# Gated delta rule, first head: two weight splits and three fills placed earlier, and the order of three ScalarE steps

### What is the reference?

```python
p = h @ w_in                                   # projections q, k, v, z
qkv = silu(causal_depthwise_conv(p[..., :GDN_QKV], conv_w))
a = where(strict, einsum('bhnid,bhnjd->bhnij', k * beta, k) * decay, 0.0)
sol = triangular_solve(a + eye, concat([v * beta, k * beta * exp(gc)]))
u, w = sol[..., :dv], sol[..., dv:]
# scan over chunks
v_new = u_c - w_c @ state
o = qd_c @ state + qk_c @ v_new
state = state * cd_c + kd_c.T @ v_new
```

### Which lines change?

In head 0, `high(0, 1)` moves from the start of the scan to before the first keys' activation; `split(0, 3)` goes right behind `split(0, 2)`, with its `high` and both evictions of the v-side tile before the first join copies; fills 24 to 26 go ahead of the first `coupled`, and fills 6, 8 and 9 move around the first keys' products. In heads 1 to 7 `high(h, 2)` moves behind the fifth new-value copy (n = 4). In heads 0 to 6 the negated copy of w moves ahead of the next keys' activation.

```diff
@@ GpSimd
                 if peeled(h):
                     split(h, 2)
+                    split(h, 3)
...
-                if not final(h):
+                if not final(h) and not peeled(h):
                     split(h, 3)
@@ ScalarE, scan
-                    beside = {0: lambda: high(h, 1),
-                              1: lambda: evict(h, 0, 0),
-                              3: lambda: (evict(h, 0, 1), high(h, 2)),
+                    beside = {1: lambda: evict(h, 0, 0),
+                              3: lambda: evict(h, 0, 1),
+                              4: lambda: high(h, 2),
                               5: lambda: evict(h, 1, 0)}
+                    if not peeled(h):
+                        beside[0] = lambda: high(h, 1)
@@ ScalarE, prepare
                 if peeled(h):
+                    high(h, 3)
+                    evict(h, 2, 0)
+                    evict(h, 2, 1)
                     m1_copies(h, 0)
...
-                if not final(h):
+                if not final(h) and not peeled(h):
                     high(h, 3)
...
-                if not final(h):
+                if not final(h) and not peeled(h):
                     evict(h, 2, 0)
...
                     silu(vT, 3 * h + 3)
-                evict(h, 2, 1)
+                else:
+                    evict(h, 2, 1)
...
                     evict(h, 3, 0)
-                    silu(kT, 3 * h + 4)
                 act.wait_ge(s_w, h + 1)
                 act.activation(wTn[:, :, :], by_chunk(pm), ACT.Copy, scale=-1.0).then_inc(s_wn, 1)
                 if not final(h):
+                    silu(kT, 3 * h + 4)
                     key_squares(h + 1)
@@ ScalarE, before head 0
             decay_exps_of_gates()
+            high(0, 1)
             silu(kT, 1)
@@ TensorE, prepare
                 if peeled(h):
-                    fill(h, *range(16, 24))
+                    fill(h, *range(16, 27))
...
-                fill(h, 24)
+                some(24)
                 query_key_products(h)
-                fill(h, 25)
+                some(25)
                 values_by_token(h)
-                fill(h, 26, 27)
+                some(26)
+                fill(h, 27)
@@ TensorE, first_scan
-                fill(0, *range(2, 6))
+                fill(0, *range(2, 7))
                 keys_by_token(0)
-                fill(0, 6, 7)
+                fill(0, 7, 8, 9)
                 key_products(0)
-                fill(0, *range(8, 16))
+                fill(0, *range(10, 16))
```

### What does the profiler show before the change?

The page is one execution under the profiler, slowest core; times in us unless marked ns, Lnnn a source line. Parts: engine busy times, 40 slices in busy tenths (PEclk is TensorE's granted clock), DMA queues, the critical chain, the costliest instruction groups (busy, mean ns, idle before and its releaser), DMA issues. The chain is left out here.

```text
span 2621.2 us, 34541 instructions
## 1 busy us (share of the span) xinstructions
PE 2542.9 (97%) x12557; PEld 2106.5 (80%) x12557; DVE 1650.2 (63%) x1799; ACT 1190.1 (45%) x1738; POOL 1314.2 (50%) x843
## 2 busy tenths in 40 slices
PE   7899999999998999999999999999999999999998
PEld 5788888888777788888887788888877788888887
DVE  5667666777167766667328657558457767676327
ACT  6445445445443444444446434434533444444444
POOL 2443434443602687875668211111502788785767
PEclk9999999999899999999999999999999999999999
DMA  3235444334543232333766211011423223234666
GB/s 129 67 109 144 128 124 129 87 109 117 138 142 109 73 121 89 112 101 124 238 225 199 88 41 41 32 56 42 160 89 110 87 99 111 98 101 154 221 216 217
DMA packets 123391, 313.06 MB, mean 119 GB/s; under 512 B 13472, under 2 KB 27360, under 8 KB 119936
## 3 DMA queue, kind: packets, MB, share of 16 engines
q1 hardware_dynamic: 119936, 288.31, 32.5%
q0 software_dynamic: 3328, 23.07, 4.7%
HBM read 247.33 MB, written 110.13 MB: 136 GB/s over the span
## 5 line engine op out<-in xcount | busy, mean ns | idle before, releaser
L535 POOL TENSOR_TENSOR f_wlo<-f_raw,f_whi 128x512 fp32r<-128x512 f32 x154 | 268.5, 1753 | 130.6 <-ACT f_whi L618 130.6
L489 POOL TENSOR_TENSOR f_wlo<-f_raw,f_whi 128x512 fp32r<-128x512 f32 (+1 forms) x120 | 192.0, 1600 | 202.5 <-ACT f_whi L587 202.5
L920 DVE TENSOR_TENSOR f_wlo<-f_raw,f_whi 128x512 fp32r<-128x512 f32 x154 | 151.4, 994 | 173.8 <-ACT f_whi L618 173.5
L618 ACT ACTIVATE f_whi<-f_raw 128x1024 fp32r<-128x1024 f32 x154 | 162.7, 1059 | 203.7 <-PE f_value L83 102.5
L489 POOL TENSOR_TENSOR f_wlo<-f_sums,f_whi 128x512 fp32r<-128x512 f32 x144 | 193.2, 1364 | 37.2 <-ACT f_whi L587 37.2
L81 PE MATMUL f_value<-x_hi,f_whi 128*128 128x512 f32 x416 | 162.9, 392 | 3.2 <-POOL f_wlo L523 1.6
L83 PE MATMUL f_value<-x_hi,f_wlo 128*128 128x512 f32 x416 | 162.6, 391 | 0.0
L82 PE MATMUL f_value<-x_lo,f_whi 128*128 128x512 f32 x416 | 162.5, 391 | 0.0
L661 ACT ACTIVATE f_kept<-f_part 128x512 f32<-128x512 f32 x108 | 64.6, 598 | 159.5 <-PE f_part L83 153.4
L2025 POOL TENSOR_TENSOR g_wlo_first<-g_raw_first,g_whi_first 128x1024 fp32r<-128x1024 f32 x15 | 36.7, 2447 | 185.1 <-ACT g_whi_first L2118 185.1
L587 ACT ACTIVATE f_whi<-f_sums 128x512 fp32r<-128x512 f32 x144 | 85.9, 623 | 90.7 <-POOL f_sums L495 90.7
(11 more groups left out here) (568 smaller groups left out, 7825.3 us busy)
## 6 DMA issues: line engine op xcount, KB each, us to landing
f_raw<-in_ffn_w_up SPq DMA_DIRECT2D x88, 512.0 KB, 3.7
f_raw<-operands_of SPq DMA_DIRECT2D x154, 256.0 KB, 2.9
f_raw<-w_sums SPq DMA_DIRECT2D x88, 256.0 KB, 3.0
w_sums<-in_ffn_w_down POOLq DMA_DIRECT2D x28, 768.0 KB, 8.1
f_raw<-in_ffn_w_down SPq DMA_DIRECT2D x66, 256.0 KB, 4.3
operands_of<-f_hid SPq DMA_DIRECT2D x22, 512.0 KB, 2.8
w_sums<-in_ffn_w_down SPq DMA_DIRECT2D x14, 768.0 KB, 7.4
w_sums<-w_sums SPq DMA_DIRECT2D x14, 768.0 KB, 6.6
```

What stands on the lines that cost most here:

```text
L489: pool.tensor_tensor(part_of(w_lo, k), source, part_of(w_hi, k).bitcast(F32), ALU.subtract) \
L535: pool.tensor_tensor(step_part(w_lo, more_lo, d)[:, far], source[:, far], step_part(w_hi, more_hi, d)[:, far].bitcast(F32), ALU.subtract). ...
L618: act.activation(step_part(w_hi, more_hi, d)[:, :], (raw + [last_raw])[r][:, :], ACT.Copy).then_inc(s_hi, 1)
L920: dve.tensor_tensor(step_part(w_lo, more_lo, d)[:, near], source[:, near], plain32(step_part(w_hi, more_hi, d)[:, near]), ALU.subtract).th ...
```

### How fast was the old version?

| What | Value |
|---|---|
| Median of three runs | 2623.12 us (2620.84 to 2625.23) |
| Profiled execution, time and span | 2622.68 us, span 2621.2 us |
| TensorE busy | 2542.9 us, 97% of the span |
| VectorE, ScalarE, GpSimd busy | 1650.2, 1190.1, 1314.2 us |
| Head 0, TensorE waits for activated keys / copied keys / second split | 0.94 / 1.61 / 3.88 us |
| Granted TensorE clock, 64.5 to 68.5 / 68.5 to 72.5 / 76.5 to 80 us | 0.85 / 0.50 / 1.00 |
| TensorE waits on copied new values, 40 to 720 us | 3.8 us in 8 |
| TensorE waits on negated w, 40 to 720 us | 4.6 us in 7, longest 2.0 |

### Faster or slower?

New time over old: 1.0037, so close to no change.

The changed kernel takes 2630.61 us (median of 7 runs, 2629.5 to 2634.68) against 2623.12 us (7 runs): ratio 1.0037, 95% interval [1.0027, 1.0047]. It is 7.5 us slower, outside the predicted range of 2618 to 2627.5 and on the side that was given a chance of 0.08. The profiled execution took 2629.5 us, its span is 2628.0 us.

What follows compares the result with a forecast made beforehand. TensorE was taken to bound the kernel (97% busy). Head 0 at -2 to +1.5 us, with -2.2 and +2.1 us cancelling in heads 1 to 7, gave 2622.5 us, range 2618 to 2627.5.

Steps and rivals of the forecast that it cites:

- TensorE then reaches fill 16 some 8 us sooner, near 74 us.: Head 0: without the 3.88 us second-split wait, its half-clock stretch and most first-key waits, fill 16 comes 8 us sooner.
- most of the 0.94 and 1.61 us waits for the first keys: Head 0, TensorE: most of these two waits for the first keys was to go, along with the 3.88 us wait.
- The way to slower that was named: Head 0: second split slows the keys' convolution, delays the inverse, fill 16 waits longer; about 2630 us; slower 0.08.
- The wait at fill 16: Head 0: new TensorE wait of 3 to 5 us for the third split, plus about 2.5 us from half clock.
- The shorter part behind the coupled products: Head 0: the next keys' turn comes about 2 us earlier relative to the start of the coupled products.
- the three causes that were named for it: Head 0: three fills less in the chain through the joins, no v-side evictions, w no longer behind the keys' activation.
- Head 0 as a whole: All head 0 terms together: a change of -2 to +1.5 us.
- These cancel: Heads 1 to 7: -2.2 us from the new-value copy against +2.1 us from w going first.
- The term of w: Loop: with w first the keys' activation ends near 205.1; about +0.35 us in six heads, +2.1 us.
- The other term: Heads 1 to 7: new-value copy no longer behind a weight copy, 0.32 us in seven heads, -2.2 us.

### Why was the prediction wrong?

**The main cause.** Two projection fills, 8 and 9, were put ahead of the first keys' products on TensorE. Fill 8 cannot start when it comes up: it needs the second weight's split from GpSimd and a PSUM half that ScalarE empties only behind the first keys' norms. TensorE runs its list in order, so the key products stand behind that wait, and the coupling matrix, the inverse, the third weight's split and the first coupled products behind them. In the trace the key products went from 62.46 to 74.38 us although the copied keys were ready at 66.5, VectorE made the coupling matrix at 76.36 instead of 66.19, and the coupled products began at 104.00 instead of 92.99. The last link there is the third split, which stands behind the inverse's blocks on GpSimd: fill 16 started behind it at 87.29 us, and eleven fills without a break led up to 104.00. Of the 7.86 us between the copied keys and their products, 2.83 were the wait for fill 8 and 5.03 the two fills themselves, nearly all at half clock. So the order would cost something even with fill 8 ready: at the full clock the twelve matmuls, 0.23 us apart, would take an estimated 2.8 us. With the two fills alone put back the changed kernel took 2622.9 us, against 2621.8 us of the kernel before; with these two fills alone moved, the kernel before went from 2621.37 to 2628.81 us.

TensorE does the same matmuls in both kernels. Its listed waits between 40 and 140 us sum to 16.7 us instead of 11.5, and its granted clock from 46 us to the first coupled products is 0.85 instead of 0.93. So, as an estimate from these figures, some 5 us of what head 0 lost are idle time and about 3 the lower clock behind it.

**The step that failed: "TensorE then reaches fill 16 some 8 us sooner, near 74 us."** It took the move of the second split as the removal of a 3.88 us wait, and never asked what else fill 8 waits for and what now stands behind it; the move of fills 8 and 9 has no term in its sum. Fill 8 has two conditions. The split was early (it ended at 61.4 us), but the other, the eviction of the first q half, ended at 69.21 us, so fill 8 started at 69.35 instead of 68.39. That is a wait of 3.38 us where 3.88 us had been, and in a worse place: before, only fills stood behind it; now the chain of the inverse does. TensorE reached fill 16 at 84.53 us, 2.4 us later than the 82.10 of before and not 8 us sooner, and waited 2.76 us there. With the two fills put back it reached fill 16 at 79.78 us, still far from 74, since the wait for the late keys stood in the place of the one that went.

**A second slip in the same step: "most of the 0.94 and 1.61 us waits for the first keys" would go.** The wait of 0.94 us became 4.00 us. ScalarE's early rounding had no data yet: the weight load was issued on SyncE at 53.20 us, behind the store and reload of the decay rows, and ScalarE waited 8.18 us for it until 57.95. The keys' activation, whose convolution had ended at 55.89, stood behind it and started at 60.32. This cost nothing by itself here: with fills 8 and 9 put back the kernel took 2622.9 us with the early rounding and 2622.91 us with the rounding put back too, because the waits for the copied keys and the split returned instead; with the two fills left ahead, putting the rounding back gave 2630.08 us. The program (the order on SyncE) and the trace of before held it: the load was issued at 53.18 us there too, and the two loads into this tile landed 4.2 to 4.6 us after their issue, so its data came near 57.6 us by estimate, behind the 55.89 us at which the keys' activation could start.

**The way to slower that was named had the time, 2630 us, and the wrong mechanism.** It had the second split slow the first keys' convolution on VectorE. The convolution's last three steps took 4.02 us (4.01 before): the split ran at 59.09, behind it. The inverse was indeed delayed, but by the late key products, and the wait at fill 16 was not longer than forecast; that the time came out near 2630 us is luck.

**The wait at fill 16 came out near its size (3 to 5 us forecast, 2.76 measured) by luck.** It was to come from TensorE being early, near 74 us, against a third split that ends near 78 and moves little. Instead TensorE was late, at 84.53 us, and the split, which stands behind the inverse's blocks on GpSimd, ended at 87.24, 9 us later than before. The two fills alone, moved in the kernel before, gave a wait of 2.79 us there as well.

**The shorter part behind the coupled products was sized right:** the next keys' turn came 29.91 us after them instead of 32.37, a gain of 2.46 us where about 2 was forecast. No run separates the three causes that were named for it. The fills that went ahead would take 4.1 us at the full clock, and part of that came back as waits that they had covered: TensorE stood idle 2.49 us for VectorE's masked query-key products and 0.87 us for the scaled values. Head 0 as a whole lost 8.55 us (125.36 to 133.91), where -2 to +1.5 was forecast.

**"These cancel" for heads 1 to 7 failed by a third of a microsecond a head.** The loop's period went from 78.52 to 78.87 us. The term of w was right: with the next keys' activation alone put back ahead of w the period was 78.57 us, so the order costs 0.30 us a head where 0.35 was forecast. The other term failed. The new-value wait of 0.32 us did go, but it was not a gain: TensorE was 0.56 us ahead at the fifth chunk, and waits for VectorE's state updates took that back by the eighth (34.99 us after the keys' turn before, 35.00 after). Five periods make 1.7 us.

These pieces do not add up to 7.5 us closely. Head 1 took 0.9 us less, and the part of the program behind the last of the next-keys turns, which took 2023.7 us before and 2021.2 after, ranged from 2021.2 to 2026.0 us over the profiles of all the kernels. Measured up to that last turn, from the same eviction ahead of head 0, the changed kernel lost 9.3 us, with the two fills put back 1.5 us, and the kernel before with the two fills alone moved 6.8 us. So the loss stands with the two fills, but single profiles do not divide it more finely than a few microseconds.

The Trainium skill, "Perfetto Trace Analysis", section "Optimization Strategy", says to take a gap on the limiting engine and identify the semaphore or semaphores waited on and the instruction that updates each. The trace agrees with the plural: in the kernel before, the 3.88 us gap ahead of fill 8 was put down to the split alone, which ended at 68.33 us, but the eviction that fill 8 also needs had ended only at 66.03, so just the last 2.3 us of the gap were the split's alone.

### What carries over to other kernels?

Before filler work is moved ahead of a step of the dependent chain, list every wait at the head of the filler, not only the one that the profile names, and date each by its engine's place in the order; filler that is not ready turns a harmless wait into a delay of the chain, and the filler's own time (here 5.03 us for two fills, nearly all at half clock) comes on top. An engine's idle stretch (here 4.76 us on ScalarE, ahead of the first keys' activation) is only room for a step whose input has landed by then, so look up the issue and the landing of its load. A wait removed from inside a recurrence (here 0.32 us in the scan over chunks) should be followed to the end of it: here the next links took it back.

### What did the runs show of the hardware that had not been expected?

A VectorE step of two elements a partition took until the GpSimd operation beside it had ended. In the changed kernel the fourth split on GpSimd and the first row step of the inverse on VectorE ran together:

```profile
87.20 2.55 POOL L2025 TENSOR_TENSOR g_wlo_first<-g_raw_first,g_whi_first 128x1024 fp32r<-128x1024 f32 x1
87.59 2.17 DVE L2452 TENSOR_TENSOR g_widerow<-g_lanea,g_lanex 128x2 f32<-128x2 f32 x1
89.84 0.16 DVE L2455 TENSOR_REDUCE g_lanex<-g_widerow 128x2 f32<-128x2 f32 x1
```

The step took 0.16 us before; here it ended at 89.76, where the split ended (89.75). In the seven profiles it took 2.17 us in the three where the fourth split ran beside it, and 0.16 us in the four where it did not, the changed kernel with fills 8 and 9 put back among them. So the fourth split, moved up, put 2.0 us into the inverse's chain as well. The half of the inverse that the coupled products need was still ready at 101.99 us, and TensorE was busy with fills until 104.00, so this did not set the time here. The Trainium skill, "SBUF — State Buffer", section "Who interferes with whom", says that a VectorE instruction with two SBUF inputs contends with a GpSimd instruction that reads SBUF, and that the port pair they share is an exclusive lock; the trace agrees, with 2.17 us against 0.16.

The low clock lasted longer where two waits came close together. The granted clock was 0.50 (1.2 of 2.4 GHz) in the windows 62 to 66, 66 to 70 and 70 to 74 us of the changed kernel, behind waits of 4.00 and 3.38 us; before, behind the one of 3.88 us, it was 0.50 from 68.5 to 72.5 and 0.79 in the 4 us after. With fills 8 and 9 put back, where a wait of 3.98 us was followed by waits of 0.61 and 0.70 us, it was 0.51 from 62 to 66 and 1.00 from 66 to 70.
